# Routing on rows before their normalisation, and gathered rows turned with every eighth column

### Which function is being tuned?

```python
def hier_moe(h, rg_w, rg_b, re_w, re_b, w_gate, w_up, w_down):
    N = h.shape[0]
    gp = jax.nn.softmax((h @ rg_w + rg_b).astype(jnp.float32), axis=-1)
    g_w, g_idx = lax.top_k(gp, 1)
    el = (h @ re_w + re_b).reshape(N, N_GROUPS, EXPERTS_PER_GROUP)
    el = jnp.take_along_axis(el, g_idx[:, :, None], axis=1)[:, 0]
    ep = jax.nn.softmax(el.astype(jnp.float32), axis=-1)
    e_w, e_idx = lax.top_k(ep, TOP_K_INNER)
    e_w = g_w * e_w / jnp.sum(e_w, axis=-1, keepdims=True)
    eid = g_idx * EXPERTS_PER_GROUP + e_idx
    comb = jnp.sum(jax.nn.one_hot(eid, N_EXPERTS, dtype=jnp.float32) * e_w[..., None], axis=1)
    y = jnp.zeros_like(h)
    for e in range(N_EXPERTS):
        he = jax.nn.silu(h @ w_gate[e]) * (h @ w_up[e])
        y = y + comb[:, e:e + 1] * (he @ w_down[e])
    return y
```

### Which lines change?

The router's weights are multiplied with the norm's gain, the rows are turned and multiplied before they are normalised, in one pass, and the logits are scaled afterwards. The work between the logits and the list of slots is put together in fewer vector instructions, and a part of the sums goes to TensorE; the gate weights are worked out later. The two halves of the first expert's weights are split at other places. The rows are stored tile by tile, in their own column order. Some waits and clock-keeping products are moved, and in the second model one scaling of the merge.

```diff
@@ sync: stores of the rows
-        sp.wait_ge(nm_rows, 2 * NT)
-        for k in range(2):
-            sp.dma_start(d_rows[k * T:(k + 1) * T, :].rearrange("(t p) d -> p t d", p=P),
-                         xn[:, :, :]).then_inc(rows_stored, 16)
+        for t in range(NT):
+            sp.wait_ge(nm_rows, NT + t + 1)
+            for k in range(2):
+                sp.dma_start(d_rows[k * T + t * P:k * T + (t + 1) * P, :], xn[:, t, :]).then_inc(rows_stored, 16)
+            if t == 1:
+                sp.wait_ge(wo_out, 8)
+                gate(w_ring[0], 2, m_up[0][0])
+                up(w_ring[0], 2, m_up[0][1])
+                down(w_ring[0], 2, m_dn[0])
@@ tensor: logits
-                for k in range(KD):
-                    last = narrow(G[t - 1][:, 0:72], [tokens(x, k, t - 1, 0) for x in hh], rt_split, 36, k)
-                last.then_inc(rt_out, 1)
+                for k in range(4 * half, 4 * half + 4):
+                    last = pe.matmul(G[t][:, 0:36], x_turn[:, k, t * P:(t + 1) * P], rt_g[:, k, :],
+                                     start=(k == 0), stop=(k == KD - 1))
...
+                pe.wait_ge(wo_free, NT + t + 1)
+                turn([X[:, t, c * P:(c + 1) * P] for c in range(4 * half, 4 * half + 4)])
@@ tensor: gathered rows
             for k in range(KD):
-                last = pe.transpose(TB[b][:, k * R:(k + 1) * R], xg[:, b, k * P:(k + 1) * P], ident[0:R, 0:R])
+                last = pe.transpose(TB[b][:, k * R:(k + 1) * R], xg[:, b, k:D:KD], ident[0:R, 0:R])
@@ vector: normalised rows
-            elif turned:
-                last = dve.scalar_tensor_tensor(out=dst[:, t, :].rearrange("p (k q) -> p q k", k=KD),
-                                                in0=X[:, t, :].rearrange("p (q k) -> p q k", k=KD),
-                                                scalar=rstd[:, t:t + 1],
-                                                in1=wide[:, :].rearrange("p (q k) -> p q k", k=KD),
-                                                op0=ALU.mult, op1=ALU.mult)
@@ vector: choice and places
-        sub(row(5), row(4), row(3)).then_inc(rt_e2_in, 1)
-        dve.wait_ge(rt_e2, 1)
-        step(dve.tensor_scalar(row(6), row(5), 1.0, None, ALU.add))
-        step(dve.reciprocal(row(7), row(6)))
-        step(mul(gate_w[:, 0, :], row(7), row(2)))
-        step(mul(gate_w[:, 1, :], gate_w[:, 0, :], row(5)))
...
-        for q in range(2):
-            dve.wait_ge(m_high, q + 1)
-            up_part(w_first, 0, q)
-        dve.wait_ge(rows_stored, 32)
...
+        def places(out, x):
+            step(mul(r2[:, :, :], pairs, x.unsqueeze(1).broadcast_to([P, 2 * NT, NE])))
+            step(reduce(out[:, :], r2[:, :, :], ALU.add))
...
-        n_trips = dve.value_load(trips[0:1, 0:1], min_val=NE // 2, max_val=TRIPS)
...
+        dve.drain().then_inc(m_y, 1)
+        dve.wait_ge(m_part, 8)
+        up_part(w_first, 0, 1)
+        rows(0, 0)
+        rows(1, 1)
+        up_next(1, 1, 0)
+        up_next(1, 1, 1)
+        period(1, 1)
+        dve.wait_ge(rt_tables, 1)
```

More of the change, by code:

```diff
@@ L185, in two_blocks_kernel @@
     rt_raw = at("rt_raw", AR + 76, [P, KD, 36])
-    rt_split = at("rt_split", AR + 77.25, [P, KD, 72], F32R)
+    rt_g = at("rt_g", AR + 77.25, [P, KD, 36])
+    x_turn = at("x_turn", 93, [P, KD, T])
+    row_hot = at("row_hot", 93, [P, 2 * NT, R])
+    slot_hot = at("slot_hot", 95, [P, 2 * NT, SLOTS])
+    cut7 = at("cut7", 97, [P, 2 * NT, T // R - 1])
+    slote = at("slote", 97.25, [1, SLOTS])
+    cnt = at("cnt", 97.5, [1, 1])
+    over = at("over", 97.625, [P, 2 * NT])
+    own = at("own", 97.6875, [P, 2 * NT])
@@ L187, in two_blocks_kernel @@
+    cut = at("cut", 97.75, [P, 2 * NT])
+    posf = at("posf", 97.8125, [P, 2 * NT])
+    row_of = at("row_of", 97.875, [P, 2 * NT])
+    starts = at("starts", 98, [P, NE])
+    more = at("more", 98.125, [NE, T // R - 1])
+    more_sum = at("more_sum", 98.1875, [NE, 1])
+    more_wide = at("more_wide", 98.25, [NE, P])
     logit = at("logit", AR + 24, [P, NT, 36])
     r1 = at("r1", AR + 24.75, [P, NT, NE])
-    r2 = at("r2", AR + 25.25, [P, NT, NE])
+    r2 = at("r2", AR + 24.75, [P, 2 * NT, NE])
@@ L190, in two_blocks_kernel @@
     pick = at("pick", AR + 25.75, [P, 2, NT, NE])
-    both = at("both", AR + 26.75, [P, NT, NE])
+    both = at("both", AR + 26.75, [P, NT, NE], F32R)
     goh = at("goh", AR + 27.25, [P, NT, NG])
-    el = at("el", AR + 27.5, [P, NT, EPG])
-    el2 = at("el2", AR + 27.75, [P, NT, EPG])
     oh = at("oh", AR + 28, [P, 2, NT, EPG])
[L196 to L199, removed]
@@ L209, in two_blocks_kernel @@
+    tris_r = at("tris_r", AR + 96, [P, P], F32R)
+    ones_r = at("ones_r", AR + 96.5, [P, P], F32R)
+    rv = at("rv", AR + 97, [P, 12, NT])
+    el = at("el", AR + 97.25, [P, NT, EPG])
+    el2 = at("el2", AR + 97.375, [P, NT, EPG])
+    g_exp = at("g_exp", AR + 97.5, [P, NT, NG])
+    id_less = at("id_less", AR + 97.625, [P, 2 * NT])
     w_first = at("w_first", AR + 32, [P, 3, 2048])
@@ L356, in two_blocks_kernel @@
     rt_exp = sem("rt_exp")
-    rt_e2_in = sem("rt_e2_in")
-    rt_e2 = sem("rt_e2")
     rt_both = sem("rt_both")
+    rt_cnt = sem("rt_cnt")
     rt_cum = sem("rt_cum")
+    rt_more = sem("rt_more")
+    rt_starts = sem("rt_starts")
+    m_part = sem("m_part")
     rt_hot = sem("rt_hot")
@@ L1122, in _ @@
         phase_mark()
-        pe.wait_ge(rt_low_done, 1)
+        pe.wait_ge(rt_g_made, 1)
+        pe.wait_ge(turn_free, chunk[0])
         first = chunk[0]
[L1128 to L1136, removed]
-                for k in range(KD):
-                    last = narrow(G[t - 1][:, 0:72], [tokens(x, k, t - 1, 0) for x in hh], rt_split, 36, k)
-                last.then_inc(rt_out, 1)
@@ L1141, in _ @@
-        keep_clock(8, TB[0])
+        for i in range(2 * NT + 2):
+            if i >= 2:
+                t, half = (i - 2) // 2, (i - 2) % 2
+                pe.wait_ge(turn_free, first + i - 1)
+                for k in range(4 * half, 4 * half + 4):
+                    last = pe.matmul(G[t][:, 0:36], x_turn[:, k, t * P:(t + 1) * P], rt_g[:, k, :],
+                                     start=(k == 0), stop=(k == KD - 1))
+                if half:
+                    last.then_inc(rt_out, 1)
+            if i < 2 * NT:
+                t, half = i // 2, i % 2
+                pe.wait_ge(wo_free, NT + t + 1)
+                turn([X[:, t, c * P:(c + 1) * P] for c in range(4 * half, 4 * half + 4)])
@@ L1142, in _ @@
+        keep_clock(4, TB[0])
         pe.wait_ge(rt_both, 1)
+        for q in range(NT):
+            last = pe.matmul(SB[1][0:NE, 0:8], both[:, q, :], ones_r[:, 0:8], start=(q == 0), stop=(q == NT - 1))
+        last.then_inc(rt_cnt, 1)
         for t in range(NT):
             for q in range(t + 1):
[L1145 to L1148, removed]
+                last = pe.matmul(SB[0][:, t * NE:(t + 1) * NE], ones_r[:, :] if q < t else tris_r[:, :],
+                                 both[:, q, :], start=(q == 0), stop=(q == t))
@@ L1149, in _ @@
         last.then_inc(rt_cum, 1)
-        keep_clock(13, TB[0])
+        pe.wait_ge(rt_more, 1)
+        pe.matmul(G[0][:, 0:NE], more_wide[:, :], cst[0:NE, C_TRI:C_TRI + NE], start=True, stop=True)
+        pe.matmul(G[0][:, NE:2 * NE], more_wide[:, :], cst[0:NE, C_TRIS:C_TRIS + NE], start=True, stop=True)\
+          .then_inc(rt_starts, 1)
+        keep_clock(4, TB[0])
         pe.wait_ge(rt_hot, 1)
@@ L1154, in _ @@
         last.then_inc(rt_list, 1)
-        phase_end(5)
+        keep_clock(4, TB[0])
+        phase_mark()
+        pe.wait_ge(rt_tables, 1)
         m_gath = [m_gath0, m_gath1]
@@ L1178, in up @@
             pe.wait_ge(m_xt, j + 1)
-            pe.wait_ge(m_high, 2 * j + 2)
+            if isinstance(j, int) and j == 0:
+                pe.wait_ge(m_part, 8)
+            else:
+                pe.wait_ge(m_high, 2 * j)
             for k in range(KD):
@@ L1229, in _ @@
         phase_end(6)
+        pe.wait_ge(nm_rows, 2 * NT + 5)
+        keep_clock(4)
         phase_end(7)
@@ L1741, in _, with merged @@
         phase_mark()
+        def merged(c):
+            act.wait_ge(pj_sum, c + 1)
+            act.activation(merged_high[c // 4][:, c % 4, :], gates[:, c, :], ACT.Copy).then_inc(pj_high, 1)
         for b in range(4):
+            if b % 2:
+                for m in range(3):
+                    merged(4 * (b // 2) + m)
             act.wait_ge(pj_out, 4 * (b + 1))
@@ L1747, in _, with rows_ahead @@
             if b % 2:
[L1748 to L1751, removed]
+                merged(4 * (b // 2) + 3)
         phase_mark()
-        def rows_ahead(n0, out, free, r, more=True):
+        def rows_ahead(n0, out, free, r, more=True, beside=None):
             root_table()
@@ L1765, in rows_ahead @@
                 norm_tile(NT * r + t, t, free, NT + t + 1)
+                if beside:
+                    beside(t)
             if more:
@@ L1768, in rows_ahead, with first_part, router_rows @@
                 ahead(n0 + 3)
```

(202 more changed lines are left out.)

36 lines of the change are left out of this document (7 added, 29 removed).

### What does the profiler show before the change?

How to read it: one execution, slowest core, us unless ns; L and a number is a source line. 1 busy time by engine, 2 the same in 40 slices (tenths; PEclk the granted TensorE clock), 3 DMA queues, 4 the chain that set the end, 5 groups by cost and what they waited for, 6 DMA issues and landing times.

```text
span 2623.0 us, 31295 instructions
## 1 busy us (share of the span) xinstructions
PE 2487.6 (95%) x11720; PEld 1951.4 (74%) x11720; DVE 987.7 (38%) x1668; ACT 964.3 (37%) x1589; POOL 932.2 (36%) x777
## 2 busy tenths in 40 slices
PE   6999989899994999999999899999899999999998
PEld 5766677455553998899987678888687777788886
DVE  3166444778885223353334521111211113311112
ACT  3234433356663244343343332222333333422223
POOL 4332141324451334323333045454522221444444
PEclk9999999899997999999999999999999999999999
DMA  5411036499993223311232123333221111232332
GB/s 165 157 51 62 33 115 233 180 380 397 383 364 130 65 69 109 108 40 65 82 100 78 33 80 97 96 96 96 83 95 65 63 35 49 72 102 88 103 88 86
DMA packets 209132, 314.06 MB, mean 120 GB/s; under 512 B 19792, under 2 KB 139216, under 8 KB 199296
## 3 DMA queue, kind: packets, MB, share of 16 engines
q1 hardware_dynamic: 201312, 299.79, 33.6%
q0 software_dynamic: 7712, 12.76, 1.5%
HBM read 300.81 MB, written 22.71 MB: 123 GB/s over the span
## 4 chain that ended last, share of the span: by engine, by line
PE 42%; issue 34%; POOL 17%; DVE 3%; DMA 2%; ACT 1%; SPq 0%; POOLq 0%; DVEq 0%; ACTq 0%
POOL w_low L2797 17%; PE bank L808 8%; PE bank L810 7%; PE bank L809 7%; PE bank L1204 4%; PE bank L1183 2%; PE bank L1188 2%; PE bank L1345 2%; DMA w_ring<-in_w_gate 2%; PE bank L1367 2%; PE bank L847 1%; PE bank L1014 1%; PE bank L948 1%; ACT w_high L1586 1%; PE bank L1354 1%
## 5 line engine op out<-in xcount | busy, mean ns | idle before, releaser
L2797 POOL TENSOR_TENSOR w_low<-raw,w_high 128x512 fp32r<-128x512 f32 x592 | 777.6, 1344 | 1400.1 <-ACT w_high L1586 1400.1
L808 PE MATMUL bank<-h_high,w_high 128*128 128x512 f32 x1088 | 437.3, 402 | 13.0 <-DVE h_low L2091 7.7
L810 PE MATMUL bank<-h_high,w_low 128*128 128x512 f32 x1088 | 426.5, 392 | 0.0
L809 PE MATMUL bank<-h_low,w_high 128*128 128x512 f32 x1088 | 425.8, 391 | 0.0
L1586 ACT ACTIVATE w_high<-raw 128x2048 fp32r<-128x2048 f32 x149 | 284.5, 1909 | 319.5 <-PE bank L810 314.9
L808 PE MATMUL bank<-w_high,h_high 128*128 128x512 f32 (+2 forms) x832 | 333.9, 401 | 20.7 <-POOL w_low L2797 10.8
L810 PE MATMUL bank<-w_high,h_low 128*128 128x512 f32 (+2 forms) x832 | 313.3, 377 | 0.0
L809 PE MATMUL bank<-w_low,h_high 128*128 128x512 f32 (+2 forms) x832 | 313.2, 376 | 0.0
L808 PEld LDWEIGHTS bank<-h_high,w_high 128*128 128x128 f32 x1088 | 205.6, 189 | 70.1 <-issue 15.8
L810 PEld LDWEIGHTS bank<-h_high,w_low 128*128 128x128 f32 x1088 | 205.4, 189 | 44.3
L809 PEld LDWEIGHTS bank<-h_low,w_high 128*128 128x128 f32 x1088 | 205.8, 189 | 38.8
(11 more groups left out here) (339 smaller groups left out, 3537.3 us busy)
## 6 DMA issues: line engine op xcount, KB each, us to landing
raw<-in_ffn_w_gu SPq DMA_DIRECT2D x88, 512.0 KB, 4.5
raw<-in_a_w_in SPq DMA_DIRECT2D x72, 512.0 KB, 4.7
w_ring<-in_w_gate SPq DMA_DIRECT2D x35, 1024.0 KB
w_ring<-in_w_up SPq DMA_DIRECT2D x35, 1024.0 KB
w_ring<-in_w_down SPq DMA_DIRECT2D x35, 1024.0 KB, 7.6
raw<-in_ffn_w_down SPq DMA_DIRECT2D x40, 512.0 KB, 4.6
raw<-in_w_in SPq DMA_DIRECT2D x34, 512.0 KB, 4.5
raw<-in_b_w_in SPq DMA_DIRECT2D x24, 512.0 KB, 5.3
```

The lines of the kernel that those rows point to most:

```text
L808: pe.matmul(out, sta[0], mov[0], start=start, stop=False)
L809: pe.matmul(out, sta[0], mov[1], start=False, stop=False)
L810: return pe.matmul(out, sta[1], mov[0], start=False, stop=stop)
L2797: last = pool.tensor_tensor(out=w_low[:, slot, cols], in0=raw[:, slot, cols], in1=w_high[:, slot, cols].bitcast(F32), op=ALU.subtract)
```

### How long did it take before?

| what | value |
|---|---|
| median of 3 runs | 2627.8 us (2622.74 to 2627.84) |
| the profiled execution | 2624.89 us, span 2623.0 us |
| granted TensorE clock, mean | 0.979 |
| PE busy | 2487.6 us (95%) |
| PE weight loads busy | 1951.4 us (74%) |
| DVE, ACT, POOL busy | 987.7, 964.3, 932.2 us |
| DMA | 314.06 MB |

### What was expected?

A chain of small vector steps was taken to hold TensorE back in routing, and TensorE itself to set the pace among the experts; 2627.8 - 20 (routing) + 38 (strided turns) gave about 2646 us, between 2605 and 2678.

### Faster or slower?

The kernel now needs 1.2% less time.

The changed kernel takes 2590.51 us (median of 4 runs, 2588.14 to 2593.56) against 2625.27 us before (median of 4): a ratio of 0.9878, 95% interval 0.9861 to 0.9894. It is faster by some 35 us.

The account below looks back on a forecast made before the run.

Parts of the forecast that it names:

- Shorter routing: Routing stretch, last normalised row tile to first expert product, 49.5 us: shortening its chain saves 18 to 22 us, say 20.
- some 6 were forecast: Routing stretch: logits from rows before normalising, in one pass instead of split halves, come some 6 us earlier.
- The condition set for it: Routing stretch: the 18 to 22 us are saved as long as the stores of the rows don't come last.
- Strided turns: Expert slots: TensorE's every-eighth-column loads cost 1.0 to 1.6 us per slot, 35 to 58 over 36, 38 taken after waits vanish.
- The strongest way to the other side: Expert turns: strided loads hide under products or 64 columns bind; only the saving is left, about 2607 us; faster 0.33.

### Why was the prediction wrong?

The prediction gave 2646 us, slower by 18; the kernel became faster by 35, from 2625.27 to 2590.51 us. Three savings make the measured outcome, told here by the profiled executions of before and after: 20.7 us in the routing stretch, from the last output product to the first down product of the experts (64.9 to 44.2 us); 13.4 us in the second model, from its last attention score to its feed-forward part (62.2 to 48.8); and 8.3 us in the first model's output projection (98.8 to 90.5). Against them the strided turns cost 9.8 us among the experts (306.0 to 315.8). Outside these stretches 3.8 us more were saved behind the experts, 3.1 of them in the second model ahead of its last attention score; no run shows why.

**Shorter routing, priced at 18 to 22 us, likeliest 20: right.** It measured 20.7 us, and putting the other edits back left it within 1.5 us of that; with the other edits made and the routing left as it was, the stretch stayed at 64.7 us. By the prediction's own marks, from the start of the last normalised tile to the first expert product, 49.5 us became 30.0 (425.40 to 455.35), in the changed kernel:

```profile
425.40 1.28 DVE L2154 SCALAR_TENSOR_TENSOR xn<-X,rstd,g_wide 128x1024 f32<-128x1024 f32 x1
...
455.35 2.11 PE L1209 MATMUL bank<-up_high,xt 128*128 128x512 f32 x8 [0.17 <-DVE xt L2122]
```

Of these 19.6 us the logits give 5.4, counted from that tile (some 6 were forecast), the steps from the logits to the mask of picks 3.1, those from the mask to the list of slots 8.3, where the subtraction of 3.43 us had stood, and the way from the list to the first product 2.8. The condition set for it also held: with all row stores to wait for, the first gather was issued about 1 us after the list of slots (448.30 to 449.36 us). A little is still left there. The last thing ahead of the list is a row of eight TensorE products that only keep the clock up:

```profile
440.75 6.38 PE bank L849 x8
447.13 1.08 PE bank L1174 x16
...
448.30 0.21 DVE slot_rows L2490
```

VectorE had finished its last input to the list, `slot_hot`, at 445.44 us (444.87 and 0.57 us), so some 1.7 us are spent behind these products; they run at a granted clock of 0.57 (440.6 to 447.2 us), and eight such products at 448.12, at 1.00, take 3.70 us. No run takes them out.

**Strided turns, 35 to 58 us, 38 net: mis-sized, and the step that turned the sign.** TensorE now turns each gathered slot of 64 rows with every eighth column, and the prediction priced that at 1.0 to 1.6 us for each slot. The mechanism exists, but it is 0.38 us: eight turns take 1.02 instead of 0.64 us, 48 ns more for each of them. Over 36 slots that would be 13.7 us; the experts grew by 9.8, since slots that wait for an expert's weights take some of it up. The chain of waits of the changed kernel at such slots:

```profile
523.93 11.09 DMA w_ring<-in_w_gate
...
542.93 10.80 DMA w_ring<-in_w_gate
...
561.62 10.91 DMA w_ring<-in_w_gate
```

These loads start 19.00 and 18.69 us apart, and 18.96 and 18.72 in the kernel before: there the slower turn costs nothing. With the contiguous turn put back alone, the experts fell by 10.5 us and the kernel from 2590.5 to 2584.0 us. With 10 in place of 38 us the sum would have been about 2618 us, faster than before, but still 27 us above what was measured.

The wrong size came from reading a mean duration as a rate. The loads of strided tokens have a mean of 282 ns with little idle time between, which was taken as loads that stand one behind the other. TensorE's weight loads of the kernel before in order of time (start, duration) show that they overlap:

```profile
900.42 0.31 PEld L808 LDWEIGHTS bank<-w_high,h_high 128*128 128x128 f32 x1
900.66 0.31 PEld L809 LDWEIGHTS bank<-w_low,h_high 128*128 128x128 f32 x1
900.90 0.31 PEld L810 LDWEIGHTS bank<-w_high,h_low 128*128 128x128 f32 x1
```

Each takes 0.31 us, but they start 0.24 us apart, hardly more than loads of columns that lie together, which take 0.19 us and start 0.23 us apart:

```profile
405.24 0.19 PEld L808 LDWEIGHTS bank<-w_high,merged_high 128*128 128x128 f32 x1
405.47 0.19 PEld L809 LDWEIGHTS bank<-w_low,merged_high 128*128 128x128 f32 x1
405.69 0.19 PEld L810 LDWEIGHTS bank<-w_high,merged_low 128*128 128x128 f32 x1
```

The idle time was small because one load was under way when the next began, and the busy time of one line hides that, as three lines take turns. What a turn pays is read between starts: eight in 0.64 us, 80 ns apart, before, and in 1.02 us, 128 ns apart, after, while the mean duration rose from 143 to 200 ns. The turn's loads in the kernel before, 424 to 1260 us:

```profile
L1168 PEld LDWEIGHTS bank<-cst,xg 64*128 64x128 f32 x296 | 21.9, 143 | 34.3 <-issue 27.6 <-DMA xg<-d_rows,gather_rows 6.7
```

The Trainium skill's page SBUF — State Buffer (section Door 1) says that an access to a new 16-byte line pays a penalty. The trace agrees that columns 32 bytes apart load more slowly (200 against 143 ns), and behind products of 512 columns, where columns are 16 bytes apart, nearly nothing of it is left (0.24 against 0.23 us between starts).

**The edits outside the routing, not priced at all: 21.7 us left out.** The prediction gave no reason for putting them at nothing. They were in the diff as a reordering of ScalarE's copies, a move of the router's weights from ScalarE to VectorE, and two small moves in the second model; of these the description of the change names only one, the earlier scaling of the merge, which by the runs is worth up to 1.5 us. The three others pay, and each by an engine's order of work.
- The norms of three tiles were moved behind the last tile's remainder on VectorE. With that order put back alone, the stretch went from 48.8 to 61.2 us in one run: TensorE waits 7.9 us instead of 1.5 for the remainder, and the granted clock after it is 0.63 to 0.86 of the full 2.4 GHz where it is 1.00 in the changed kernel. The wait is 6.4 of the 12.4 us, products that start more slowly at the lower clock 6.3, of which 1.6 lie ahead of the wait and are not explained by this order.
- ScalarE's copies of merged rows came ahead of a wait for the whole product. With the old order put back alone the projection took 98.4 us instead of 90.5.
- That gain needs the router's weights to leave ScalarE, and their move brings nothing without the copies' order: the 98.4 us were measured with the router's weights on VectorE, and the kernel before has 98.8. In the kernel before, the new order of copies together with the moves in the second model took 2618.2 us, with the projection at 100.0 us, since ScalarE waited 15.9 us for the router's loads ahead of the next split; with that split given to VectorE too, 2606.8 us and 91.5.

**The strongest way to the other side, 2607 us if the turns cost nothing, named the right side and missed by 16 us.** It had the routing's gain right, too little cost in the turns, and none of the order edits; the two errors are of opposite sign, so that its nearness is in part luck.

### What carries over to other kernels?

Price every moved line of a diff, also those far from its title: here an engine that stops in its queue for something it doesn't need yet (a whole product, a small load, squares of other tiles) was worth as much as the shorter routing, and two such stops in a row pay only when both are gone. Read what a pipelined instruction costs from the distance between starts where nothing hides it, never from its mean duration; a small idle time beside overlapping instructions is no proof of a bound. The column order can stand in VectorE's write of the rows, once, instead of in TensorE's read of every slot: in this kernel that takes 2584.0 us, against 2590.5 (four runs each, taken at different times: 2582.4 to 2586.0 and 2588.1 to 2593.6).

### What was not expected of the hardware?

Weight loads with columns 16 bytes apart last 0.31 us in the trace and still start every 0.24 us, behind products of 512 columns; with columns that lie together it is 0.19 and 0.23 us. In turns, where the products have only 64 columns, columns 32 bytes apart widen the distance between starts from 80 to 128 ns. No run varies the width of the products or the distance of the columns alone.

A wait of TensorE cost more here than its own time. With the norms' order and the merge's earlier scaling both put back, the stretch in the second model lost 12.2 us: 6.4 by a wait of 7.9 instead of 1.5 us, 1.5 by another, and some 4 behind them. The products after the wait start 0.43 us apart, where they start 0.23 us apart before it, and the granted clock falls to 0.51 in the stretch with the wait (1474 to 1482 us): they run at the lower level, 1.2 GHz. TensorE's products as they start again in that run:

```profile
1480.76 0.76 PE L820 MATMUL bank<-w_high,h_high 128*128 128x512 f32 x1 [7.93 <-DVE h_low L2122]
1481.32 0.63 PE L821 MATMUL bank<-w_low,h_high 128*128 128x512 f32 x1
1481.75 0.63 PE L822 MATMUL bank<-w_high,h_low 128*128 128x512 f32 x1
```
